# Second layer's attention: forgetting and memory heads interleaved chunk by chunk

## The edit

The sample's chunks of both kinds now come first. Then, in the second layer, the twos of forgetting chunk c and of memory chunk c are mixed: forgetting block 3, memory blocks 0 and 1, forgetting 2, forgetting 1, memory blocks 2 and 3, forgetting 0. Bank numbers are taken in the order in which the chunks close, memory c before forgetting c, so the two chunks that are open together lie in different banks. The output projection takes the chunks in that order. The number and the form of the instructions stay the same, and so does the first layer.

```diff
-        def chunk(kind, tiles, c, pairs):
+        def two(kind, tiles, c, bank, pair, last):
+            units = []
+            for h, t in pair:
+                keys = MT_TOK if kind == "mem" else (P * (t + 1) if t < TT else PAST + LS)
+                per = 1 if kind == "mem" else 2
+                units.append(Step(kind="unit", att=kind, u=take("unit"), h=h, t=t, c=h // per, e=h % per, per=per,
+                                  nq=P if t < TT else LS, nk=keys, layer=layer, j=bank))
+            twos.append(Step(kind="two", rows=units, first=not twos, last=last, layer=layer, j=bank, c=c, t=tiles, att=kind))
+
+        for kind, heads in branches:
             bank = take("bank")
...
-        for kind, heads in branches:
-            base_c = HC if kind == "mem" else 0
-            if kind == "mem":
-                chunk(kind, TT, base_c, [[(h, TT), (h + 1, TT)] for h in heads if h % 2 == 0])
-                for h in heads:
-                    branch_bank[layer, base_c + h] = chunk(kind, 0, base_c + h, [[(h, t), (h, t + 1)] for t in range(0, TT, 2)])
-            else:
-                chunk(kind, TT, base_c, [[(h, TT), (h + 1, TT)] for h in heads if h % 2 == 0])
-                for c in range(len(heads) // 2):
-                    branch_bank[layer, c] = chunk(kind, 0, c, [[(2 * c, t), (2 * c + 1, t)] for t in reversed(range(TT))])
+            for h in heads[::2]:
+                two(kind, TT, HC if kind == "mem" else 0, bank, [(h, TT), (h + 1, TT)], h + 2 == len(heads))
+        for c in range(HC):
+            mem, fox = take("bank"), take("bank") if layer else None
+            branch_bank[layer, HC + c], branch_bank[layer, c] = mem, fox
+            order = [("fox", 3), ("mem", 0), ("fox", 2), ("fox", 1), ("mem", 2), ("fox", 0)] if layer else [("mem", 0), ("mem", 2)]
+            for kind, t in order:
+                if kind == "mem":
+                    two("mem", 0, HC + c, mem, [(c, t), (c, t + 1)], t == 2)
+                else:
+                    two("fox", 0, c, fox, [(2 * c, t), (2 * c + 1, t)], t == 0)
...
-                            order = [HC, HC + 1, HC + 2, HC + 3, 0, 1, 2, 3] if s.layer == 1 else None
+                            order = [k for c in range(HC) for k in (HC + c, c)] if s.layer == 1 else None
```

More of the change, by code:

```diff
@@ L240, in attend @@
         twos = []
-        def chunk(kind, tiles, c, pairs):
-            bank = take("bank")
[L244 to L253, removed]
```

## What the kernel has to compute

```python
def mem_attend(q, k, v):
    s = jnp.einsum('blhd,bmhd->bhlm', q, k).astype(jnp.float32) * MEM_SCALE
    p = jax.nn.softmax(s, axis=-1).astype(v.dtype)
    return jnp.einsum('bhlm,bmhd->blhd', p, v)

def fox_attention(q, k, v, Fq, Fk, q_off):
    ...
        s = jnp.einsum('bqhd,bkhd->bhqk', qb, k).astype(jnp.float32) * FOX_SCALE
        s = s + jnp.swapaxes(fqb, 1, 2)[..., None] - Fk_t
        s = jnp.where(kpos[None, :] <= qpos[:, None], s, -jnp.inf)
        p = jax.nn.softmax(s, axis=-1).astype(v.dtype)
        return jnp.einsum('bhqk,bkhd->bqhd', p, v)
...
        x = x + jnp.concatenate([op, om], axis=-1) @ w_out[i]
        x = x + swiglu(x, g_ffn[i], w_gu[i], w_down[i])
```

## The kernel as it stood

| | us |
|---|---|
| median of 3 runs | 1237.77 (1237.73 to 1237.99) |
| profiled execution: its own time | 1238.03 |
| profiled execution: span | 1236.2 |
| PE busy | 1214.3 (98%) |
| DVE busy | 987.5 (80%) |
| ACT busy | 655.2 (53%) |
| PE's share of the chain that ended last | 88% |
| second layer's attention, first scores to last values | 714.3 to 789.3 |
| one exponential there, 384 keys / 256 keys | 0.58 / 0.48 |
| one maximum there, 384 keys / 256 keys | 0.55 / 0.42 |

### Its profile

The page is one execution under the profiler, slowest core; times in us unless marked ns, Lnnn a source line. Parts: engine busy times, 40 slices in busy tenths (PEclk is TensorE's granted clock), DMA queues, the critical chain, the costliest instruction groups (busy, mean ns, idle before and its releaser), DMA issues.

```text
span 1236.2 us, 23212 instructions
## 1 busy us (share of the span) xinstructions
PE 1214.3 (98%) x9050; PEld 1171.3 (95%) x9050; DVE 987.5 (80%) x1601; ACT 655.2 (53%) x1180; POOL 83.5 (7%) x117
## 2 busy tenths in 40 slices
PE   7999999999999999999999999999999999999997
PEld 7998999999999999999989986899999999999997
DVE  6767557999999999975775477557999999999962
ACT  5657434455555555555764467534554555555542
POOL 2000000002001001102001100000001000100103
PEclk9999999999999999999999999999999999999999
DMA  7243122216325433525344210122225433532622
GB/s 225 70 137 122 52 86 86 69 54 151 108 77 119 118 94 93 141 80 164 120 137 127 86 55 2 34 78 81 67 62 134 117 94 92 127 103 82 155 68 85
DMA packets 197132, 122.14 MB, mean 99 GB/s; under 512 B 6307, under 2 KB 189251, under 8 KB 197024
## 3 DMA queue, kind: packets, MB, share of 16 engines
q1 hardware_dynamic: 185792, 101.23, 27.8%
q0 software_dynamic: 11040, 19.37, 7.0%
q10 hardware_dynamic: 192, 0.06, 0.0%
HBM read 106.67 MB, written 6.90 MB: 92 GB/s over the span
## 4 chain that ended last, share of the span: by engine, by line
PE 88%; DVE 6%; issue 2%; ACT 2%; DMA 0%; ACTq 0%; DVEq 0%
PE ACCP L1833 31%; PE ACCP L1854 22%; PE MISC L1854 21%; PE ACCP L1949 3%; PE ACCP L2102 3%; PE ACCP L2073 2%; PE MISC L1870 2%; PE MISC L2044 1%; PE MISC L2057 1%; DVE EL L1456 1%; DVE WL L1425 1%; PE MISC L1876 1%; DVE BL L1754 1%; PE MISC L2061 1%; ACT EH L1107 1%
## 5 line engine op out<-in xcount | busy, mean ns | idle before, releaser
L1089 ACT ACTIVATE WH<-RAW 128x1024 fp32r<-128x1024 f32 (+2 forms) x149 | 144.2, 968 | 126.7 <-PE ACCP L1833 108.9
L1107 ACT ACTIVATE EH<-SB 128x1024 fp32r<-128x1024 f32 (+1 forms) x116 | 112.7, 971 | 157.4 <-DVE SB L1450 70.1
L1425 DVE TENSOR_TENSOR WL<-RAW,WH 128x1024 fp32r<-128x1024 f32 (+2 forms) x148 | 165.8, 1120 | 19.0 <-ACT WH L1089 18.0
L1456 DVE TENSOR_TENSOR EL<-SB,EH 128x1024 fp32r<-128x1024 f32 (+1 forms) x116 | 128.7, 1110 | 5.4 <-ACT EH L1107 3.4
L1833 PE MATMUL ACCP<-XH,WH 128*128 128x288 f32 x512 | 111.2, 299 | 0.9 <-DVE XL L1568 0.9
L1833 PE MATMUL ACCP<-XH,WL 128*128 128x288 f32 x512 | 109.7, 296 | 0.0
L1833 PE MATMUL ACCP<-XL,WH 128*128 128x288 f32 x512 | 109.6, 296 | 0.0
L1854 PE MATMUL MISC<-BH,EH 128*128 128x288 f32 x360 | 106.8, 297 | 1.6 <-DVE EL L1456 1.5
L1854 PE MATMUL ACCP<-BH,EH 128*128 128x288 f32 x360 | 106.5, 296 | 0.0
L1854 PE MATMUL MISC<-BL,EH 128*128 128x288 f32 x360 | 106.2, 295 | 0.0
L1854 PE MATMUL ACCP<-BL,EH 128*128 128x288 f32 x360 | 106.2, 295 | 0.0
(11 more groups left out here) (350 smaller groups left out, 3474.0 us busy)
## 6 DMA issues: line engine op xcount, KB each, us to landing
RAW<-in_w_gu SPq DMA_DIRECT2D x88, 512.0 KB, 4.1
RAW<-in_w_down SPq DMA_DIRECT2D x48, 384.0 KB, 3.8
RAW<-in_w_in SPq DMA_DIRECT2D x16, 512.0 KB, 4.0
RAW<-in_w_mem_kv SPq DMA_DIRECT2D x16, 512.0 KB, 3.7
RAW<-in_w_out SPq DMA_DIRECT2D x16, 512.0 KB, 3.9
X<-PC POOLq DMA_DIRECT2D x48, 144.0 KB, 3.1
RAW<-in_w_down SPq DMA_DIRECT2D x16, 256.0 KB, 2.9
RAW<-in_w_kv SPq DMA_DIRECT2D x8, 512.0 KB, 3.7
```

The lines of the kernel that those rows point to most:

```text
L1089: a.activation(panel_in(WH, w % SPLIT_SLOTS, p), panel_in(RAW, p % RAW_SLOTS, p), ACT.Copy).then_inc(split_ready(w, True)[0], 1)
L1107: a.activation(EH[:, first:first + n, 0:nh], mixtures(s)[:, first:first + n, 0:nh], ACT.Copy).then_inc(block_hi, n)
L1425: v.tensor_tensor(panel_in(WL, w % SPLIT_SLOTS, p), panel_in(RAW, p % RAW_SLOTS, p), panel_in(WH, w % SPLIT_SLOTS, p), ALU.subtract).then_ ...
L1456: v.tensor_tensor(EL[:, first:first + n, 0:nh], mixtures(s)[:, first:first + n, 0:nh], EH[:, first:first + n, 0:nh], ALU.subtract).then_in ...
```

## Timing with the edit

The kernel now needs 0.54% more time.

The change makes the kernel slower: 1244.34 us (median of 6, 1243.37 to 1245.63) against 1237.78, a ratio of 1.0054 with a 95% interval of 1.0044 to 1.0065. That is 6.6 us more, where 3.2 were forecast, and above the range. A second measurement on another occasion gave 1.0053 (1.0038 to 1.0068). The profiled execution of the changed kernel took 1245.63 us, with a span of 1243.8; it was the longest of the six, so its span is 7.6 us above that of before. The executions of the changed kernel lie in two groups, three with a granted clock of 0.998 at 1243.4 to 1243.8 us and three with 0.995 to 0.997 at 1244.9 to 1245.6; the median falls between them, while all six of before lie at 1237.7 to 1238.0.

A forecast was written before the change was run, and what follows sets the result against it. PE was taken to set the pace; bank waits of 3.0 to 4.2 us, less some 0.5 us of waits no longer met, gave about plus 3.2 us: 1241.0 us, range 1238.5 to 1242.8.

The forecast's parts named there:

- PE sets the pace, and evening out ACT and DVE brings nothing: In forgetting twos, PE is busy 11.87 of twelve microseconds; evening out ACT and DVE wins only some tenths of a microsecond.
- The values of the next forgetting chunk wait for the bank of the one just closed: At borders between forgetting chunks, the next chunk's first values must wait until HH and HL of the closed chunk are written.
- The size of the bank's wait: 0.8 to 1.2 us at each of three borders, about 0.6 behind the sample's forgetting chunk, 3.0 to 4.2 in all.
- The step that failed: In the mixed second-layer attention, the sum added only the bank's wait, 3.0 to 4.2 us, and none for ACT's copies.
- half a microsecond was even taken off for waits that would go: On PE, waits that a late PE no longer meets were taken off, some 0.5 us.
- The strongest way to the other side: In heavy twos, mixing removes more hidden PE waits for exponentials and copies than the bank costs: about 1237, not slower.

## Looking back

### Why the prediction was wrong: one of two waits was foreseen

The main cause of the slowdown is that mixing the twos makes PE, the engine that sets the pace, wait in two places: for the PSUM bank of a chunk just closed (until DVE has written HL, the low part of that chunk, out of it), and for ACT's copies of transposed probabilities out of PSUM, which stand in ACT's order behind the exponentials of a two with 512 or 384 keys. PE itself has the same instructions. The kernel went from 1237.78 to 1244.34 us. With the banks crossed, so that no chunk starts in the bank just closed, the changed kernel took 1241.57; with ACT's copies ahead of its exponentials 1242.00; with both 1236.71, level with before (1237.62 measured beside it, ratio 0.9992, 0.9983 to 1.0002). The two together are the whole of the loss.

The lengths of attention below run, in the trace, from the second layer's first memory scores to the first matmul of the output projection: 74.95 us before, 82.53 in the changed kernel. A border is where one forgetting chunk ends and the next begins.

- **PE sets the pace, and evening out ACT and DVE brings nothing.** Right. PE was busy for 11.87 of 12 us in a row of forgetting twos before, and the mixed order with both waits removed needs 74.24 us of attention against 74.06 for the unmixed one with the same edit of ACT. Why the pairs of chunks don't get shorter shows in the chain of waits: four matmuls of memory scores take 1.06 us in the mixed order and 0.87 in a row of memory twos, and two such groups lie in each pair of chunks, 0.4 us; the same pair takes 14.72 against 9.96 + 2 x 2.20 = 14.36. With the chunks in the new order but the twos of each kept together, where every memory two also follows forgetting values, they take 1.06 as well, and the attention was 0.9 us longer than before. What makes these matmuls slower there wasn't tested.

- **The values of the next forgetting chunk wait for the bank of the one just closed.** Right, and shown: with ACT's copies out of the way the profile names HL as the releaser of the values, 1.4 us at each of three borders and 0.8 behind the sample's chunk; with the banks crossed these waits are gone. The Trainium skill ("Perfetto Trace Analysis", Optimizing Tensor Performance, Matmuls) says that independent groups of matmuls should go round different PSUM banks, so that emptying one overlaps the next group. The trace agrees, with these 5.0 us as the price where they don't.

- **The size of the bank's wait.** Forecast were 0.8 to 1.2 us at each border and 3.0 to 4.2 in all. In the changed kernel the four waits of the values come to 3.6 us, the longest 1.0; crossing the banks alone saves 3.9 us of attention. Taken alone, with the copies first, it is 5.2. The size was right for the kernel as changed, and too low as the price of the cause. The forecast set 2.5 us until HL is written against 1.45 of other work of PE. Measured with the copies first are 2.64 and 1.51, and 0.26 from the end of HL to the first values, a term that the sum had at nothing: 1.39 us at a border.

- **The step that failed: the bank was the only cost in the sum; new waits for ACT's copies were put at nothing, and half a microsecond was even taken off for waits that would go.** The argument was that ACT and DVE have room, as they are busy for 7.5 and 7.8 of 12 us. Busy shares say nothing of where an instruction stands in its engine's order. After the 512-key two ACT idles 1.85 us for a maximum, then works off two exponentials of 0.69 us, and the copies that PE needs to go on stand behind the first and the second. This was so before as well (2.11 us idle), and the second copy ended 2.48 us after the scores of that two in both kernels. In rows of forgetting twos PE had 2.65 us of transposes, values and scores to cover this; beside memory twos it has 2.09. Putting the copies first takes 3.1 us of attention off the changed kernel (82.53 to 79.44) and 4.4 off the one with crossed banks. The trace counts only 1.9 us of waits of the transposes, though. The rest is hidden in what the records of PE count as busy: with the copies first PE is shown as busy in the attention for 74.31 us instead of 76.59, and with the banks crossed too for 74.03 instead of 76.30, 2.3 less each time for the same instructions. The Trainium skill ("Perfetto Trace Analysis", Tensor Engine Instruction) says that the end of a matmul in the profile is estimated, and that ACT and DVE work strictly in order. The trace agrees on both: in the kernel before the chain of waits has 0.13 us of waiting in the middle of six transposes that the timeline shows as one busy piece, and in the changed kernel copies whose input was ready at 761.94 start at 762.66 and 763.59, each behind an exponential.

- **The strongest way to the other side**, that mixing with light twos removes hidden waits for exponentials and copies, was the wrong way round for the copies. Hidden waits for them were there, worth 0.9 us of attention when ACT's order was turned round in the kernel before (1236.89 us beside 1237.91, ratio 0.9994, 0.9984 to 1.0003, so not shown by the times), and mixing raised them to 4.4. PE's one counted wait for exponentials fell from 0.5 us to 0.2, but it did so with the twos of each chunk kept together as well, so that is not the mixing's doing.

Before and after differ by 7.6 us of attention in the traces and by 6.6 in the medians. Most of this gap comes from where the medians fall. In the second measurement the executions with a granted clock of 0.998 took 1243.5 us (two) against 1236.1 for before (three, their middle), those below it 1245.3 (two) against 1238.0 (ten): 7.3 us each time. So the change costs some 7.3 us, and the forecast missed it by more than the medians say.

### What to carry to other kernels

When two streams share a pair of PSUM banks, write down for each first write of a bank how many pipeline steps (one for each two) ago that bank was closed; one step was too few here (1.4 us each time), and giving the new chunk the bank of the stream that closed two steps earlier removed the wait. Where light steps go next to heavy ones, look at what stands ahead of each instruction on its engine and not at the engine's busy share: what the pacing engine needs next should come before what needs a long reduction first. Measure two such edits alone and together, as each wait hides part of the other: here they saved 3.9 and 3.1 us alone and 8.3 together. Judge them by the length of the stretch in the trace and not by the sum of the waits that the profile counts.

### What the runs showed of the hardware

Four matmuls of 128x256 fp32 memory scores took 1.06 us behind the values of forgetting heads (weights of 128x64) and 0.87 in a row of memory twos, at a granted clock of 1.00 both times. The prediction had taken PE's time as given by the number and form of its instructions. The profile's releaser can name an instruction that was not waited for but ended at nearly the same time: for the 0.91 us wait it named a copy that ended at 770.71, which these values don't need, and HL, which they do need, had ended at 770.70. PE's busy time can hold waits: the same matmuls of the attention were shown as busy for 76.3 us with ACT's copies behind its exponentials and for 74.0 with the copies ahead of them.
